# Expert tokens as rows from a device-memory table, turned on TensorE, in place of gather products

**Profiler page.** One profiled execution on the slowest core, in us unless ns is written; L12 is line 12 of the kernel. 1 busy time (PEld: TensorE's weight loads), 2 busy tenths in 40 slices (PEclk: granted clock), 3 DMA queues, 4 the chain that ended last, 5 costly groups with the idle time before them and its releaser, 6 DMA issues.

```text
span 1530.6 us, 20552 instructions
## 1 busy us (share of the span) xinstructions
PE 1473.3 (96%) x7665; PEld 1256.6 (82%) x7665; DVE 1193.2 (78%) x1003; ACT 993.5 (65%) x850; POOL 47.2 (3%) x34
## 2 busy tenths in 40 slices
PE   7997989999998789999999999999999999999997
PEld 7887879999886678888888888888888888888785
DVE  4857666555668478888888888888888888898986
ACT  4744245444557367777777777768777777777773
POOL 1020000000030000000000000000000000000100
PEclk9998999999999999999999999999999999999999
DMA  9540135555553169999999999999999999999993
GB/s 339 169 137 1 56 110 193 188 195 186 170 194 111 42 247 390 366 343 394 375 338 384 364 357 377 382 363 350 382 368 349 389 361 345 390 376 337 376 393 146
DMA packets 196051, 433.66 MB, mean 283 GB/s; under 512 B 7026, under 2 KB 29780, under 8 KB 195876
## 3 DMA queue, kind: packets, MB, share of 16 engines
q1 hardware_dynamic: 194996, 430.12, 77.9%
q0 software_dynamic: 1008, 2.91, 0.5%
HBM read 427.76 MB, written 5.24 MB: 283 GB/s over the span
## 4 chain that ended last, share of the span: by engine, by line
PE 92%; DVE 4%; ACT 1%; issue 1%; DMA 0%; SPq 0%; POOL 0%; DVEq 0%; ACTq 0%
PE bank L478 28%; PE bank L480 28%; PE bank L479 28%; PE bank L900 2%; PE bank L717 2%; PE bank L945 2%; DVE w_lo L1323 1%; PE bank L464 1%; DMA raw<-in_e_w_in_dram 0%; ACT w_hi L1012 0%; DVE att_s L1401 0%; ACT arena L1228 0%; PE bank L632 0%; ACT x_hi L1036 0%; DVE arena L1631 0%
## 5 line engine op out<-in xcount | busy, mean ns | idle before, releaser
L1323 DVE TENSOR_TENSOR w_lo<-raw,w_hi 128x2048 fp32r<-128x2048 f32 x402 | 919.7, 2298 | 224.5 <-ACT w_hi L1012 224.0
L1012 ACT ACTIVATE w_hi<-raw 128x2048 fp32r<-128x2048 f32 x402 | 769.6, 1917 | 301.9 <-PE bank L480 301.8
L478 PE MATMUL bank<-w_hi,x_hi 128*128 128x512 f32 x1120 | 441.9, 395 | 7.1 <-DVE x_lo L1889 2.7
L480 PE MATMUL bank<-w_lo,x_hi 128*128 128x512 f32 x1120 | 436.4, 390 | 0.0
L479 PE MATMUL bank<-w_hi,x_lo 128*128 128x512 f32 x1120 | 435.7, 389 | 0.0
L478 PEld LDWEIGHTS bank<-w_hi,x_hi 128*128 128x128 f32 x1120 | 210.4, 188 | 50.0 <-issue 4.4
L480 PEld LDWEIGHTS bank<-w_lo,x_hi 128*128 128x128 f32 x1120 | 210.2, 188 | 44.4
L479 PEld LDWEIGHTS bank<-w_hi,x_lo 128*128 128x128 f32 x1120 | 210.5, 188 | 41.8
L478 PE MATMUL bank<-w_hi,a_hi 128*128 128x512 f32 x536 | 210.1, 392 | 3.3 <-DVE a_lo L1902 3.3
L479 PE MATMUL bank<-w_hi,a_lo 128*128 128x512 f32 x536 | 209.4, 391 | 0.0
L480 PE MATMUL bank<-w_lo,a_hi 128*128 128x512 f32 x536 | 209.4, 391 | 0.0
(11 more groups left out here) (319 smaller groups left out, 914.6 us busy)
## 6 DMA issues: line engine op xcount, KB each, us to landing
raw<-in_o_exp_w_gate_up_dram SPq DMA_DIRECT2D x224, 1024.0 KB, 6.8
raw<-in_o_exp_w_down_dram SPq DMA_DIRECT2D x112, 1024.0 KB, 6.6
raw<-in_e_ffn_w_gate_up_dram SPq DMA_DIRECT2D x22, 1024.0 KB, 5.1
raw<-in_e_w_in_dram SPq DMA_DIRECT2D x14, 1024.0 KB, 12.3
raw<-in_o_w_qkv_dram SPq DMA_DIRECT2D x12, 1024.0 KB, 5.1
raw<-in_e_ffn_w_down_dram SPq DMA_DIRECT2D x11, 1024.0 KB, 4.9
raw<-in_e_w_out_dram SPq DMA_DIRECT2D x4, 1024.0 KB, 5.0
raw<-in_o_w_out_dram SPq DMA_DIRECT2D x4, 1024.0 KB, 5.0
```

The source lines that it names most:

```text
L478: pe.matmul(dst, lhs[0], rhs[0], start=first, stop=False, skip_group_check=True)
L480: return pe.matmul(dst, lhs[0], rhs[1], start=False, stop=final, skip_group_check=True)
L1012: act_e.activation(w_hi[:, k % SPL, :], raw[:, k % RAW, :], ACT.Copy).then_inc(S["hi_done"], 1)
L1323: dve.tensor_tensor(w_lo[:, k % SPL, :], raw[:, k % RAW, :], w_hi[:, k % SPL, :].bitcast(f32), ALU.subtract).then_inc(S["lo_done"], 1)
```

**Old kernel.**

| what | value |
|---|---|
| median of 3 runs | 1531.95 us (1531.82 to 1534.55) |
| the profiled execution | 1532.35 us, its span 1530.6 us |
| PE busy | 1473.3 us, 96% of the span |
| DVE busy | 1193.2 us, 78% |
| ACT busy | 993.5 us, 65% |
| POOL busy | 47.2 us, 3% |
| chain that ended last | PE 92%, DVE 4%, ACT 1% |
| 780 to 900 us, inside the experts | PE 119.92 of 120, DVE 104.22, ACT 90.50, 363 GB/s |
| gather products (L900), all | 256, 275 ns each by the median |
| transposes of activations (L945), all | 224, 272 ns each by the median |

**Task.**

```python
def moe_swiglu(h, w_router, w_gate_up, w_down):        # h: 256 tokens x 1024, normalised
    logits = (t @ w_router).astype(F32)
    top_v, top_i = lax.top_k(logits, 2)
    gates = jax.nn.softmax(top_v, axis=-1)
    combine = jnp.sum(jax.nn.one_hot(top_i, 8, dtype=F32) * gates[..., None], axis=1)
    out = jnp.zeros_like(t)
    for e in range(8):
        out = out + combine[:, e:e + 1] * swiglu(t, w_gate_up[e], w_down[e])   # inner width 3584
```

**Change tried.** The normalised rows of all tokens are also written to a table in device memory, one block of 128 rows for each expert behind a first block, and an indirect DMA per 128 tokens and choice puts each row in its expert's place (rows without a place go to spare ones behind). The blocks are filled with zeros before, in the attention stage. The rows of experts 1 to 7 are loaded from the table in the middle of the expert before (chunk 24) and turned by 8 transposes. Expert 0 keeps the gather products. `places` runs ahead of expert 0, with four more operations. The matrix of `permutation` is made for expert 0 alone.

```diff
+        spot = sb("spot", [P, 2 * NT], i32)
+        x_rows = nc.dram_tensor("x_rows_dram", ((NE + 4) * P, DM), f32, kind="Internal").ap()
+        x_sb = area(3840, DM)
@@ sync, inside expert_loads
                         if c == 12:
                             save_rows(e, base)
+                        if c == 24:
+                            load_rows(e, base)
+            def load_rows(e, base):
+                p = (base - N_MOE) // (NE * PER_E)
+                sp.wait_ge(S["g_ps"], e + (p * NE + 1))
+                sp.wait_ge(S["x_put"], 16 * 2 * NT * (p + 1))
+                sp.dma_start(x_sb[:, :], x_rows[bass.ds(e * P + P, P), :]).then_inc(S["x_sb_in"], 16)
@@ gpsimd, before head_root(2, 0, 4)
+            gp.memset(gain[:, BLK:DM], 0.0).then_inc(S["x_zero"], 1)
+            gp.wait_ge(S["x_zero"], 1)
+            for half in range(2):
+                gp.dma_start(x_rows[0:(NE + 1) * P, half * BLK:(half + 1) * BLK].rearrange("(b p) d -> p b d", p=P),
+                             gain[:, BLK:DM].unsqueeze(1).to_broadcast([P, NE + 1, BLK])).then_inc(S["x_zeroed"], 16)
@@ gpsimd, after norm(3)
+            gp.wait_ge(S["x_zeroed"], 32)          # ahead of the load of gain
+            def put_rows(p):
+                gp.wait_ge(S["place_done"], p + 1)
+                if p == 1:
+                    gp.wait_ge(S["x_sb_in"], 16 * NE)
+                for i in range(2 * NT):
+                    gp.indirect_dma_start(x_rows[:, :], bass.IndirectOffsetOnAxis(ap=spot[:, i:i + 1], axis=0),
+                                          hn[:, i % NT, :], None).then_inc(S["x_put"], 16)
             def fetch_rows(p):
-                gp.wait_ge(S["place_done"], p + 1)
                 gp.wait_ge(S["y_saved"], 16 * NE * (p + 1))
+            put_rows(0)
             fetch_rows(0)
@@ tensor
+            def turn_x(n):
+                pe.wait_ge(S["x_sb_in"], 16 * n)
+                for kc in range(KC):
+                    m = pe.transpose(bank[1 + 2 * (kc // 4)][:, (kc % 4) * P:(kc % 4 + 1) * P],
+                                     x_sb[:, kc * P:(kc + 1) * P], ident)
+                m.then_inc(S["g_ps"], 1)
                 if not final:
-                    gather(e + (p * NE + 2))
+                    turn_x(e + (p * NE + 1))
                 down(ES - 1)
@@ vector, places()
-                link(dve.tensor_tensor(held, held, in_last, ALU.mult))
                 link(dve.tensor_scalar(slot_of, slot_of, float(P), None, ALU.is_lt))
                 link(dve.tensor_tensor(held, held, slot_of, ALU.mult))
+                link(dve.tensor_tensor(slot_of, row_of, cst(C_ROW, 4), ALU.subtract))
+                link(dve.tensor_tensor(slot_of, slot_of, held, ALU.mult))
+                link(dve.scalar_tensor_tensor(slot_of, slot_of, float(-P), cst(C_ROW, 4), ALU.add, ALU.add))
+                dve.tensor_copy(spot[:, :], slot_of)
+                link(dve.tensor_tensor(held, held, in_last, ALU.mult))
@@ vector, experts()
                         turn_act(j)
-                        if j == 1 and final:
-                            places()
                         if j == 2 and final:
                             weighted_permutation()
-                        if j == 5 and not final:
-                            permutation(e + 1)
@@ vector, expert_pass()
                 gathered(p * NE + 49)
+                places()
                 with dve.Fori(0, NE - 1) as e:
```

More of the change, by code:

```diff
@@ L32 @@
 C_IO8 = C_SIN + 128
-NCONST = C_IO8 + 8
+C_ROW = C_IO8 + 8
+NCONST = C_ROW + 4
 N_IN = 0
@@ L74, in shape_constants @@
     c[:, C_IO8:C_IO8 + 8] = np.arange(8)[None, :]
+    c[:, C_ROW:C_ROW + 4] = (NE + 1) * P + row + P * np.arange(4)[None, :]
     return c
@@ L273, in build @@
             permT_ps permT_done permc_done sc_ps sc_add a_tr flag_done out_done y_saved yg_in
-            place_done rows_added""".split()
+            place_done rows_added
+            x_zero x_zeroed x_put x_sb_in rows_scaled""".split()
         S = {n: ctx.enter_context(nc.semaphore(n)) for n in names}
@@ L450, in _ @@
             with gp.If(over > 0):
+                put_rows(1)
                 fetch_rows(1)
@@ L975, in experts @@
                 if not final:
-                    gather(e + (p * NE + 2))
+                    turn_x(e + (p * NE + 1))
                 down(ES - 1)
             def expert_pass(p):
-                gather(p * NE + 1)
+                gather(p + 1)
                 with pe.Fori(0, NE - 1) as e:
```

**After the run.** The edit hardly moved the run time (+0.27%).

| | before | changed |
|---|---|---|
| median of 10 runs | 1532.36 us (1530.83 to 1534.55) | 1535.4 us (1533.91 to 1541.47) |
| ratio, 95% interval | | 1.0027 [1.0019, 1.0035] |
| the profiled execution | 1532.35 us, span 1530.6 | 1534.04 us, span 1531.8 |
| mean granted clock of that execution | 0.988 | 0.983 |

The kernel became slower by 0.27% by the ratio, about 4 us (0.0027 times 1532.36); the two medians lie 3.0 us apart. The forecast was 1527.

A forecast was written before the change was run, and what follows sets the result against it. TensorE was taken to bound the expert stage, issuing almost without a gap. 1532 less 3.9 (seven boundaries), less 1.7 (last expert), plus 0.5 (table traffic) gave about 1527 us, 8 in 10 between 1523 and 1531.

The forecast's parts named there:

- Little of the saved PE time lies on the path, since a_lo comes no earlier: End of experts, seven boundaries: PE saves about 2.4 us each, but only some 0.55 us is gained, 3.9 us in all.
- The rest turns into a new wait of PE for a_lo: End of experts: PE, free near 1146.4, waits for a_lo until about 1148.0; the saving beyond 0.55 us goes there.
- The slot arithmetic leaves the last expert: 1.7 us: Last expert: PE's 1.68 us idle behind a late weight split goes; ahead of expert 0 the longer chain fits VectorE's idle time.
- The table's traffic at 0.5 us: Attention and expert stages: zeroing writes, scatters and seven row loads beside the weight stream, allowed 0.5 us of cost.
- its rival: Around the experts' start: zeros, scattered rows and descriptor work delay weight chunks or VectorE 8 us, near 1535; slower given 0.08.

**Why the prediction was wrong.**

**The main cause.** The change freed TensorE at seven places where it can't go on anyway, and the idle time that came there let its clock fall. It waits 2.0 us for a_lo, the part of the last block's activations that VectorE makes, at the end of each of the first seven experts (13.9 us in all, none before). Behind four of these waits in the profiled execution the granted clock fell to 1.2 GHz, down products started 0.43 us apart instead of 0.23, and the stretch to the next boundary took 122.5 us, where one without a fall took 120.9 and the kernel before 121.4. With the waits filled by 8 useless products each, everything else of the change in place, the kernel took 1527.7 us instead of 1535.4.

**Little of the saved PE time lies on the path, since a_lo comes no earlier: right.** The transposes save about 2.6 us of PE per expert (3.5 us from the first gather product to the first down product, against eight starts 0.11 us apart), and 0.5 us of it was gained at an undisturbed boundary; 0.55 was forecast. The wait was put at 1.6 us (1146.4 to 1148.0) and is 2.0, because the eight transposes are done 1.04 us after the first starts and not 1.3, and the product starts 0.13 us after a_lo is done (904.80 against 904.67), a step that was left out.

**"The rest turns into a new wait of PE for a_lo": the step that failed.** The wait was named and taken to cost nothing more. It costs 1.6 us where the clock falls behind it. In the profiled execution: seven times 0.5 gained, four times 1.6 lost, 2.9 us lost in sum where 3.9 were to be gained. With transposes of the first 128 rows in the gather's place (so on the wrong tokens) and nothing else of the change, no table and no traffic, the kernel took 1537.3 us, 0.33% over the kernel before. With 16 more transposes in each wait of the changed kernel, in place of products, the wait fell to 0.23 us, the clock stayed up, and the kernel took 1529.47 us: it is the idle time that counts. The Trainium skill (TensorE: Matmul & The Clock Gate, HAM oscillation — how this bites in real kernels) tells of a kernel in which a wait for data between groups of matmuls lowers the clock for the next group, each time anew. The traces here agree in kind but not each time: it happened at four boundaries of seven, behind waits of 2.0 us, shorter than the ones there.

**"The slot arithmetic leaves the last expert: 1.7 us": right.** Moving it alone gave 1530.26 us against 1532.14, and the wait of 1.68 us went. Ahead of expert 0 the 20 operations took from 547.20 to 551.05 us, and VectorE still waited 1.45 us for ScalarE behind them.

**The table's traffic at 0.5 us: not contradicted, and its rival fell.** The strongest way to a slower kernel was said to be this traffic. With all of it in place and gather products on TensorE the kernel took 1531.17 us, ratio 0.9997 [0.9987, 1.0006]; that is 0.9 us over the kernel in which the slot arithmetic alone was moved, give or take 1.6. Gate and up chunks landed later than before (7.4 us by the median, before 6.8), but they did so without the table as well (7.2 us with the transposes alone, 7.2 with the slot arithmetic alone), so this isn't the table's doing as far as shown. ScalarE now waited for data 9 times between 560 and 1500 us, 6.7 us in all (4 times, 2.9 us, with the slot arithmetic alone), but TensorE never waited for a weight chunk. The kernel did come out slower, by another way than the one named; that it landed at the 1535 us of that rival is chance.

**The sum.** Its terms without falls, 3.9 and 1.7 gained and 0.5 lost, gave 1527; the kernel with the waits filled took 1527.7. The accounting of the falls is that of one execution, of 1534.04 us. The median is 1.4 us higher, and the slower executions have the lower mean clock: 0.977 and 0.979 at 1541.47 and 1540.37 us, 0.983 and 0.984 at 1534. That fits more falls in them, but only one execution was traced, so their number isn't shown. Falls at the three boundaries left would add 4.8 us and the slowest took 7.4 more, so the boundaries can't be all of it; the kernel before spreads as well, from 1530.43 us at a mean clock of 0.990 to 1534.99 at 0.986. Nor is it known what decides at which boundary the clock falls: the seven waits look the same.

**What to carry to other kernels.**

Before work is taken off TensorE, look for what the next product waits for. If that doesn't come earlier, the freed time becomes a wait, and a wait of 2 us in a busy stream could cost another 1.6 us by the clock here. Two ways out, neither tried here: shorten what it waits for (ScalarE's copy of the last activations to a_hi started at 903.37 us, when a weight copy that ran from 901.55 was done), or put work there that is needed anyway. What was tried is useless work in the wait, and it was enough to bring the gain back; when a wait can't be avoided, compare the spacing of the same matmuls ahead of it and behind it, and the granted clock of that stretch.

**What the runs showed of the hardware.**

A wait of TensorE of 2.0 us, between stretches in which it was busy all the time, was followed by a stretch at 1.2 GHz at four boundaries of seven, in two kernels: the third to sixth in one, the second and the fourth to sixth in the other. It began at once behind one of these waits (904.80 us), 0.6 to 1.6 us later behind the others: in these rows of the changed kernel from the timeline of PE, the spacing grows from 0.23 to 0.42 us at 1150.82.

```profile
1149.80 0.49 PE L509 MATMUL bank<-w_hi,a_hi 128*128 128x512 f32 x1 [1.98 <-DVE a_lo L1945]
1150.13 0.40 PE L510 MATMUL bank<-w_hi,a_lo 128*128 128x512 f32 x1
...
1150.60 0.42 PE L509 MATMUL bank<-w_hi,a_hi 128*128 128x512 f32 x1
1150.82 0.62 PE L510 MATMUL bank<-w_hi,a_lo 128*128 128x512 f32 x1
1151.24 0.63 PE L511 MATMUL bank<-w_lo,a_hi 128*128 128x512 f32 x1
```

Waits of 0.2 us at the same places were followed by none, at fourteen boundaries of two kernels. The one wait of 1.68 us, in the last expert of the kernel before, was followed by none either: behind it (1435.06 us) the products start 0.23 to 0.24 us apart from the second on.

Transposes held the clock: 28 of them in a row, 128x128 in float32, about 3.1 us by their starts, left it at 2.4 GHz at all seven boundaries. The Trainium skill (TensorE: Matmul & The Clock Gate, Part 4: PE-mode transpose) says that transposes aren't counted as busy in the way products are. Float32 ones, at a clock that was up already, held it here as products do, so the measurement differs from the page, and it decides. Whether transposes alone would raise the clock from 1.2 GHz isn't shown.
